# Moving and adding seven-product groups in the MLP of a hybrid decoder block

**Profile.** How to read it: one execution, slowest core, us unless ns; L and a number is a source line. 1 busy time by engine, 2 the same in 40 slices (tenths; PEclk the granted TensorE clock), 3 DMA queues, 4 the chain that set the end, 5 groups by cost and what they waited for, 6 DMA issues and landing times.

```text
span 1983.4 us, 25770 instructions
## 1 busy us (share of the span) xinstructions
PE 1971.6 (99%) x9007; PEld 1628.3 (82%) x9007; DVE 1489.6 (75%) x1769; ACT 1241.1 (63%) x1419; POOL 175.1 (9%) x179
## 2 busy tenths in 40 slices
PE   9999999999999999999999999999999999999999
PEld 8888888888887888888888888888888788888877
DVE  5777777777788767677675556577898799888878
ACT  6666666767776555555774444557756855865773
POOL 2110120112232111210000000000000000000000
PEclk9999999999999999999999999999999999999999
DMA  7777888889997666666896766767767756776864
GB/s 249 206 206 200 214 209 204 213 228 240 246 225 225 199 199 191 192 199 182 228 239 198 213 203 233 215 212 212 211 213 214 226 195 192 227 216 193 229 204 161
DMA packets 332194, 419.54 MB, mean 212 GB/s; under 512 B 147248, under 2 KB 147696, under 8 KB 331840
## 3 DMA queue, kind: packets, MB, share of 16 engines
q1 hardware_dynamic: 331184, 415.23, 73.1%
q10 hardware_dynamic: 448, 2.24, 0.3%
q0 software_dynamic: 464, 0.77, 0.2%
HBM read 382.46 MB, written 2.16 MB: 194 GB/s over the span
## 4 chain that ended last, share of the span: by engine, by line
PE 91%; DVE 5%; ACT 2%; issue 1%; DMA 0%; DVEq 0%; ACTq 0%
PE ps L804 20%; PE ps L805 20%; PE ps L806 20%; PE ps L1103 9%; PE ps L1105 9%; PE ps L1104 9%; DVE wlo L2393 2%; PE ps L983 1%; ACT whi L1697 1%; PE ps L752 1%; ACT f_st L1763 1%; DVE ust L2426 0%; DVE fT_lo L2501 0%; DVE t_sum L2414 0%; PE ps L970 0%
## 5 line engine op out<-in xcount | busy, mean ns | idle before, releaser
L1828 DVE TENSOR_TENSOR wlo<-raw,whi 128x1024 fp32r<-128x1024 f32 x450 | 569.5, 1273 | 328.5 <-ACT whi L1214 326.9
L1214 ACT ACTIVATE whi<-raw 128x1024 fp32r<-128x1024 f32 x450 | 473.2, 1057 | 323.7 <-PE ps L806 313.4
L804 PE MATMUL ps<-whi,xT_hi 128*128 128x512 f32 x1268 | 498.3, 393 | 0.0
L806 PE MATMUL ps<-whi,xT_lo 128*128 128x512 f32 x1268 | 493.7, 389 | 0.0
L805 PE MATMUL ps<-wlo,xT_hi 128*128 128x512 f32 x1268 | 493.6, 389 | 0.0
L806 PEld LDWEIGHTS ps<-whi,xT_lo 128*128 128x128 f32 x1268 | 238.0, 188 | 50.3
L804 PEld LDWEIGHTS ps<-whi,xT_hi 128*128 128x128 f32 x1268 | 238.1, 188 | 49.1 <-issue 1.4
L805 PEld LDWEIGHTS ps<-wlo,xT_hi 128*128 128x128 f32 x1268 | 238.2, 188 | 47.2
L1697 ACT ACTIVATE whi<-raw 128x1024 fp32r<-128x1024 f32 x187 | 192.1, 1053 | 118.2 <-PE ps L1105 118.2
L2393 DVE TENSOR_TENSOR wlo<-raw,whi 128x1024 fp32r<-128x1024 f32 x156 | 184.6, 1221 | 50.1 <-ACT whi L1697 50.1
L1103 PE MATMUL ps<-whi,fT_hi 128*128 128x512 f32 x416 | 162.3, 390 | 2.7 <-DVE fT_lo L2501 2.7
(11 more groups left out here) (358 smaller groups left out, 2915.7 us busy)
## 6 DMA issues: line engine op xcount, KB each, us to landing
raw<-in_w_in SPq DMA_DIRECT2D x319, 512.0 KB, 4.3
raw<-in_w_up SPq DMA_DIRECT2D x128, 512.0 KB, 4.2
raw<-in_w_down SPq DMA_DIRECT2D x128, 512.0 KB, 4.7
raw<-in_w_ssm_out SPq DMA_DIRECT2D x64, 512.0 KB, 4.2
raw<-in_w_attn_out SPq DMA_DIRECT2D x32, 512.0 KB, 3.9
raw<-in_w_out SPq DMA_DIRECT2D x32, 512.0 KB, 4.6
arow<-arows SPq DMA_DIRECT2D x16, 512.0 KB, 4.9
x_in<-in_x SPq DMA_DIRECT2D x4, 512.0 KB, 8.3
```

The costliest lines, as they stand in the source:

```text
L804: mm(dst, xh, whi[sl][:, kk, :], start=(s == 0 and kk == 0), stop=False)
L806: last = mm(dst, xl, whi[sl][:, kk, :], start=False, stop=(s == US - 1 and kk == UK - 1))
L1214: A(whi[s % SLOTS][:, :, :], raw[s % SLOTS][:, :, :], ACT.Copy).then_inc(hi_ready, 1)
L1828: V.tensor_tensor(wlo[s % SLOTS][:, :, :], raw[s % SLOTS][:, :, :], fp(whi[s % SLOTS][:, :, :]), ALU.subtract).then_inc(lo_ready, 1)
```

**Starting point.**

| | before |
|---|---|
| median of 3 runs | 1985.15 us |
| the profiled execution's own time | 1985.47 us |
| its span in the profile | 1983.4 us |
| TensorE busy | 1971.6 us, 99% |
| VectorE busy | 1489.6 us, 75% |
| ScalarE busy | 1241.1 us, 63% |
| share of TensorE in the chain that ended last | 91% |
| share of VectorE in that chain | 5% |
| four pairs from 1468.0 us on: TensorE busy | 169.46 of 171.00 us |

**Reference program.**

```python
h = h + (g_attn * y_attn + g_ssm * y_ssm) @ w_out[layer]
u = rms_norm(h, mlp_norm_w[layer]) @ w_up[layer]        # 256 x 2048 times 2048 x 8192
h = h + jnp.square(jax.nn.relu(u)) @ w_down[layer]      # 256 x 8192 times 8192 x 2048
```

**Modification.** The first down pair of each four gets a second seven, at group 3. The second seven of the second up pair comes at group 3 of its order, not at group 4. With these, the activation sums of forms 1 and 2 are rounded at earlier steps, and the fT_lo step stands ahead of the f_sums steps. VectorE reads the banks of a finished down pair before, not after, it splits the first half of the next pair's group 1.

```diff
-DOWN_SEVEN_FIRST = (0,)
+DOWN_SEVEN_FIRST = (0, 3)
-UP_ORDER_LATE = (0, 1, 2, 4, 3, 5, 6, 7)
+UP_ORDER_LATE = (0, 1, 2, 3, 4, 5, 6, 7)
...
-FORMS_HI = ((1, 4), (2, 2), (2, 4))
-FORMS_LO = ((1, 5), (2, 5), (2, 6))
+FORMS_HI = ((1, 4), (2, 1), (2, 4))
+FORMS_LO = ((1, 5), (2, 2), (2, 5))
...
                     if m and j == 0:
-                        if (m - 1) % 4 >= 2:
-                            mlp_lo(*nxt, only=0)
                         bank_sums(m - 1)
-                        if (m - 1) % 4 < 2:
-                            mlp_lo(*nxt, only=0)
-                        mlp_lo(*nxt, only=1)
+                        mlp_lo(*nxt)
...
+                    if m and k in LOW_AT and j in LOW_AT[k]:
+                        f_lo(m - 1, LOW_AT[k].index(j))
                     if (k, j) in FORMS_MADE:
                         f_sums(m // 4, FORMS_MADE.index((k, j)))
                     if (k, j) in FORMS_LO:
                         f_sums_lo(m // 4, FORMS_LO.index((k, j)))
-                    if m and k in LOW_AT and j in LOW_AT[k]:
-                        f_lo(m - 1, LOW_AT[k].index(j))
```

**After the run.** The kernel needs nearly the same time, 0.17% more.

The changed kernel takes 1989.0 us (median of 22 runs, 1987.86 to 1991.78) against 1985.67 us for the kernel before in the same comparison (22 runs). The ratio is 1.0017, with a 95% interval of 1.0011 to 1.0023: 3.3 us slower. The profiled execution took 1989.41 us, its span 1987.4 us, 4.0 us more than before.

A forecast was written before the change was run, and what follows sets the result against it. TensorE's matmul rate was taken to set the end. Removed waits -2.7, fewer matmuls -2.8, handed back +2.8, ScalarE delay +2.2 sum to -0.5 us: 1984.5 us expected, range 1979.5 to 1989 us.

The forecast's parts named there:

- the wait of 1.5 us behind wlo: Last group of the second up pair: moving the late seven one group earlier gives VectorE time, so 1.5 us go.
- the 2.8 us of the new seven: First down pairs: 12 matmuls fewer save 2.8 us, but TensorE only reaches the fT_lo wait earlier and loses them there.
- 2.2 us more were forecast: Four first down pairs: the new seven's two roundings on ScalarE lengthen each by about 0.55 us, 2.2 us in four.
- the 0.55 us of the estimate: ScalarE, first down pair: 2.1 us of roundings enter, a narrower split and idle time absorb most, about 0.55 us stays.
- The gain from the bank reads: VectorE reads banks ahead of the half split, so TensorE's wait behind h should go, 1.2 us.
- The rival: First down pairs: transposing DMA lands 2.1 us later, f_st slips 8.4 us in four, giving 1990.9 us; slower had chance 0.17.

**Why the prediction was wrong.**

The forecast was no real change, 1984.5 us (1985.15 - 0.5 is 1984.65; the prediction rounded it down); measured were 1989.0 us, 3.3 us slower than the kernel before in the same comparison.

**The main cause.** VectorE's new order, with fT_lo (the remainder of the activations) ahead of their sums, made the kernel slower; that swap costs 4.6 us by itself. The step of the prediction that failed was the wait of 1.5 us behind wlo (the remainder of a weight tile, also made by VectorE), at the last group of the second up pair, group 7. The prediction held that moving the late seven one group earlier gives VectorE time, so that this wait goes. In the changed kernel it grew to 4.2 us. Pair by pair this is most of the miss: the second up pairs were to get 1.5 us shorter and got 2.6 us longer, 4.1 us off, while the first down pairs came out 3.8 us longer instead of 2.2, and the first up pairs 2.1 us shorter instead of 1.2.

The prediction gave the swap of fT_lo and the sums (f_sums) in the diff no price at all. The sums release a rounding on ScalarE, that rounding stands ahead of the split of group 6, and that split releases VectorE's next work. 1.14 us of fT_lo, whose result TensorE needs only in the next pair, thus reach wlo of group 7 in each of the four pairs, and they outweigh what the moved seven gains (0.93 us in the pair that was followed row by row). The swap alone, made in the kernel before, cost 4.6 us (1990.5 against 1985.95 us), and the wait behind wlo grew from 1.5 to 5.8 us. With only the swap taken out of the change, the kernel took 1986.35 us, which cannot be told from the kernel before (ratio 0.9993 to 1.0012). The reason given for the moved seven was right by itself: with the old order of fT_lo and the new place of the seven, the wait fell to 0.2 us.

**The second cause.** The new seven in the first down pair waits at its head for the remainder of its activation sums (fs_lo), which VectorE makes behind the splits of that same group: about 2.07 us in each of four pairs, 8.3 us. The prediction did not see this gate. It is worth much less than its length: with fs_lo made one step earlier, 6.4 us of wait behind fT_lo took its place, and the kernel took 1987.2 instead of 1989.0 us. With the new seven left out and the rest kept it took 1988.4 us.

**What held.** The claim that the 2.8 us of the new seven are handed back at the wait behind fT_lo was right: with fs_lo made one step earlier, the four first down pairs took 176.26 us, 1.0 us more than in the kernel before (175.24 us), where 2.2 us more were forecast. The chain on ScalarE slipped by 0.48 us (f_st starts 16.86 instead of 16.38 us after the bank reads begin), close to the 0.55 us of the estimate. The gain from the bank reads was mis-sized: 2.1 us, not 1.2 us. The three first up pairs are 0.7 us shorter each, more than the 0.40 us of idle time in the row. The profile counts idle time from the modelled end of a matmul, 0.39 us behind its start, while the next one normally starts after 0.23 us; and the matmul behind the wait takes 0.50 us and the next starts 0.34 us after it. In the kernel before, the start that should have come after 0.23 us came after 0.79 us (1640.73 to 1641.52 us).

**The rival** named in the prediction, the transposing DMA landing 2.1 us late in every pair, was not the cause. In the four first down pairs of the changed kernel f_st waited for that transfer 1.34 us once, 0.28 us once and not at all twice; in all pairs together it was 2.6 us.

The loss is therefore one of order, not of load: with fs_lo made one step earlier, fT_lo put back behind the sums and every other part kept, the kernel took 1983.5 us, 0.12% less than the kernel before (ratio 0.9979 to 0.9997). By their medians the two repairs return 1.8 and 2.65 us alone and 5.5 us together. The 2.65 us are too small a figure for the swap: with only fT_lo put back, stretches at TensorE's lower clock behind the waits for fs_lo were more frequent (granted clock over the execution 0.997 or 0.998 in 7 of 10 runs, against 3 of 22 in the changed kernel). Between runs at the same granted clock the repair returned 4.0 us (at 0.999) and 5.1 us (at 0.998), close to the 4.6 us that the swap cost alone; these are few runs, and why the clock fell more often is open.

**What to carry to other kernels.**

When a diff reorders one engine's queue, price each swap by what the delayed instruction releases on the other engines, not by its own length: here sums of 0.29 us each stood ahead of a split on ScalarE, and a 1.2 us piece, whose result TensorE needed only 18 us later (1537.24 to 1555.25 us), was put in front of them. Ask of an added group what its first wait needs and where that stands in the producer's order. A wait that is removed may hide a second one just behind it, so take from the trace when the next input is ready before counting the gain.

In-order queues are why such a swap travels. In the changed kernel the input of these sums, f_st, was complete at 1531.7 us, yet the last of them started at 1537.88 us, behind a split and fT_lo. The Trainium skill, page "PSUM — Partial Sum Buffer", section "Engine vs sequencer instructions", says that the queues of ScalarE and VectorE are strictly first in, first out; the trace agrees.

**What the runs showed of the hardware.**

TensorE's clock fell behind some short waits in a stage where it was busy otherwise. With fT_lo put back behind f_sums, three of four waits of 1.97 to 2.07 us were followed by matmuls 0.43 us apart (one stretch: granted clock 0.59 over 4.19 us, most of it at 1.2 instead of 2.4 GHz), each costing about 1.6 us; the clock rose again within these stretches, while TensorE was busy without a break. With the half split put back ahead of the bank reads it was three of four waits again. In the profiled execution of the changed kernel it was none of four waits of the same length, at a granted clock of 1.00. Without the new seven one wait of 2.34 us was followed by such a stretch (0.55 over 3.45 us). With fT_lo put back and fs_lo made earlier it was one wait of 1.87 us, and three of 1.49 to 1.71 us were not followed by one. So a wait of this size costs its length and, in some executions, about 1.6 us more; which executions, these runs do not show.

The Trainium skill, page "TensorE: Matmul & The Clock Gate", section "Wait — 56ns, not 53.3ns?", gives start-to-start distances of back-to-back matmuls at 512 columns of 426.7 ns at the lower level and 215.7 ns at the higher. The trace agrees at the lower level (0.43 us) and shows a little more at the higher (0.23 us); here the trace decides.
